# Four activation sums of the seven-product gate and up stages, moved from VectorE to GpSimd

### What does this kernel compute?

```python
D_MODEL = 1024
D_FF = 2816

def swiglu(h, w_gate, w_up, w_down):
    return (jax.nn.silu(h @ w_gate) * (h @ w_up)) @ w_down
...
    for layer in range(DEPTH):
        x = x + FFN_RES * swiglu(rms_norm(x, P['g_ffn1'][layer]), P['ffn1_w_gate'][layer], ...)
        ...   # mixer, cross-attention
        x = x + FFN_RES * swiglu(rms_norm(x, P['g_ffn2'][layer]), P['ffn2_w_gate'][layer], ...)
```

### What was edited?

The four sums of each stage are issued by GpSimd, in one run of t = 0 to 3, behind `pool_power` of the stage's norm. Their waits, operands and results are the same, and so is the place of `T_hi` in ScalarE's order and of `T_lo` in VectorE's. VectorE goes from the mean (`dve_mean`) to the rests and the spread without the sums between them.

```diff
-            def dve_t(self, dve, f, t):
+            def pool_t(self, pool, f):
+                for t in range(4):
+                    self.pool_sum(pool, f, t)
+
+            def pool_sum(self, pool, f, t):
 
                 b11, b12, b21, b22 = [Bf[:, 4 * i:4 * i + 4, h * TH:h * TH + TH] for i in range(2) for h in range(2)]
-                dve.wait_ge(t_b, KC * f + (4 if t == 0 else KC))
+                pool.wait_ge(t_b, KC * f + (4 if t == 0 else KC))
                 if t in (1, 3):
-                    dve.wait_ge(t_f, 4 * f + t)
+                    pool.wait_ge(t_f, 4 * f + t)
                 a, b, op = [(b12, b11, ALU.subtract), (b22, Tf[:, 0], ALU.add), (b22, b12, ALU.add),
                             (b21, Tf[:, 1], ALU.subtract)][t]
-                dve.tensor_tensor(Tf[:, t], a, b, op).then_inc(t_f, 1)
+                pool.tensor_tensor(Tf[:, t], a, b, op).then_inc(t_f, 1)
...
                 if first:
                     dve_mean(dve, r)
-                    self.dve_t(dve, f, 0)
-                    self.dve_t(dve, f, 1)
                 else:
-                    self.dve_t(dve, f, 0)
-                    self.dve_t(dve, f, 1)
                     dve_mean(dve, r)
-                    self.dve_t(dve, f, 2)
-                    self.dve_t(dve, f, 3)
                     self.dve_t_low(dve, f, 0)
                 self.dve_spread(dve, own, r)
                 gate(0)
                 if first:
                     dve_split(dve, ph, 0, 1, 2)
                     up(0)
-                    self.dve_t(dve, f, 2)
-                    self.dve_t(dve, f, 3)
                     self.dve_t_low(dve, f, 0)
                     self.dve_t_low(dve, f, 1)
...
             pool_power(pool, 0)
+            Q.pool_t(pool, 0)
             pool_chunks(pool, 1)
...
             pool_chunks(pool, 3)
+            Q.pool_t(pool, 1)
             pool_chunks(pool, 4)
+            Q.pool_t(pool, 2)
             pool_chunks(pool, 5)
...
             pool_chunks(pool, 7)
+            Q.pool_t(pool, 3)
             pool_final(pool, NRES)
```

### What did one profiled run look like?

How to read it: one execution, slowest core, us unless ns; L and a number is a source line. 1 busy time by engine, 2 the same in 40 slices (tenths; PEclk the granted TensorE clock), 3 DMA queues, 4 the chain that set the end, 5 groups by cost and what they waited for, 6 DMA issues and landing times.

```text
span 2506.6 us, 48981 instructions
## 1 busy us (share of the span) xinstructions
PE 2450.9 (98%) x20572; PEld 2390.0 (95%) x20572; DVE 1659.6 (66%) x2602; ACT 1125.8 (45%) x1646; POOL 176.2 (7%) x143
## 2 busy tenths in 40 slices
PE   8999999999999999999999999999899999999998
PEld 8999999988998999999999999999889999999998
DVE  7888434334686598853788843777746684888822
ACT  6555322234434555542555622444445353655622
POOL 0000000012200100000000000001111111000001
PEclk9999999999999999999999999999999999999999
DMA  5334324221676243342333332222325693333431
GB/s 138 101 106 115 98 76 120 73 78 43 203 234 212 85 118 101 96 116 83 86 108 101 109 102 79 69 69 65 109 69 147 193 315 111 101 102 101 110 97 46
DMA packets 476901, 281.06 MB, mean 112 GB/s; under 512 B 24940, under 2 KB 465005, under 8 KB 476707
## 3 DMA queue, kind: packets, MB, share of 16 engines
q1 hardware_dynamic: 449720, 230.83, 33.4%
q0 software_dynamic: 8704, 33.56, 3.6%
q10 hardware_dynamic: 18314, 14.45, 1.8%
HBM read 261.31 MB, written 17.69 MB: 111 GB/s over the span
## 4 chain that ended last, share of the span: by engine, by line
PE 86%; DVE 6%; ACT 4%; DMA 2%; issue 2%; POOL 0%; SPq 0%; ACTq 0%; DVEq 0%
PE ACC L484 14%; PE ACC L486 13%; PE ACC L485 13%; PE ACC L1126 8%; PE ACC L1125 8%; PE ACC L1127 8%; PE M L1125 2%; PE M L1126 2%; PE M L1127 2%; PE ACC L2981 1%; DVE w_lo L585 1%; DMA raw<-in_xa_w_v 1%; PE M L2206 1%; ACT w_hi L579 1%; ACT Bf L1234 1%
## 5 line engine op out<-in xcount | busy, mean ns | idle before, releaser
L585 DVE TENSOR_TENSOR w_lo<-raw,w_hi 128x1024 fp32r<-128x1024 f32 (+1 forms) x162 | 220.8, 1363 | 404.7 <-ACT w_hi L579 403.9
L579 ACT ACTIVATE w_hi<-raw 128x1024 fp32r<-128x1024 f32 (+1 forms) x162 | 189.5, 1170 | 534.9 <-PE ACC L486 527.1
L485 PE MATMUL ACC<-hid_lo,w_hi 128*128 128x260 f32 x1408 | 397.6, 282 | 0.0
L484 PE MATMUL ACC<-hid_hi,w_hi 128*128 128x260 f32 x1408 | 397.3, 282 | 0.0
L486 PE MATMUL ACC<-hid_hi,w_lo 128*128 128x260 f32 x1408 | 397.0, 282 | 0.0
L484 PE MATMUL ACC<-xg_hi,w_hi 128*128 128x260 f32 x1152 | 331.2, 287 | 3.1 <-DVE w_lo L600 2.4
L485 PE MATMUL ACC<-xg_lo,w_hi 128*128 128x260 f32 x1152 | 326.1, 283 | 0.0
L486 PE MATMUL ACC<-xg_hi,w_lo 128*128 128x260 f32 x1152 | 326.0, 283 | 0.0
L1125 PE MATMUL ACC<-T_hi,wq 128*128 128x260 f32 x1120 | 316.5, 283 | 0.0
L1126 PE MATMUL ACC<-T_lo,wq 128*128 128x260 f32 x1120 | 316.2, 282 | 0.0
L1127 PE MATMUL ACC<-T_hi,wq 128*128 128x260 f32 x1120 | 316.0, 282 | 0.0
(11 more groups left out here) (662 smaller groups left out, 6133.5 us busy)
## 6 DMA issues: line engine op xcount, KB each, us to landing
raw<-in_ffn_w_down SPq DMA_DIRECT2D x64, 704.0 KB, 4.6
wraw<-in_ffn_w_gate SPq DMA_DIRECT2D x80, 512.0 KB, 4.6
wraw<-in_ffn_w_up SPq DMA_DIRECT2D x80, 512.0 KB, 5.1
cache<-in_cache_mem_v POOLq DMA_DIRECT2D x16, 1024.0 KB, 8.6
raw<-in_gd_w_in SPq DMA_DIRECT2D x32, 512.0 KB, 4.1
raw<-in_ml_w_in SPq DMA_DIRECT2D x24, 512.0 KB, 3.9
cache<-in_cache_mem_k POOLq DMA_DIRECT2D x12, 1024.0 KB, 7.6
raw<-in_xa_w_q SPq DMA_DIRECT2D x16, 512.0 KB, 4.8
```

What stands on the lines that cost most here:

```text
L484: pe.matmul(out, wh, xh, start=begin, stop=False)
L485: pe.matmul(out, wh, xl, start=False, stop=False)
L579: act.activation(w_hi[:, j % 2, 0:n], raw[:, (j + d) % 4, 0:n], ACT.Copy).then_inc(w_hi_done, 1)
L585: dve.tensor_tensor(w_lo[:, j % 2, 0:n], raw[:, (j + d) % 4, 0:n], w_hi[:, j % 2, 0:n].bitcast(F32), ALU.subtract).then_inc(w_split, 1)
```

### What were the times without the change?

| what | value |
|---|---|
| median of 3 runs | 2503.51 us (2503.18 to 2505.39) |
| profiled execution, its own time | 2508.44 us |
| its span in the trace | 2506.6 us |
| PE, DVE, ACT, POOL busy | 98%, 66%, 45%, 7% of the span |
| chain that ended last | PE 86%, DVE 6%, ACT 4%, DMA 2%, POOL 0% |
| `Tf` on DVE (L1250), 16 of 128x1040 | 1.23 to 1.25 us each |
| `T_hi` on ACT (L1240), 16 | 1.06 to 1.08 us each |
| `rtok` power on POOL (L632), 8 | 1.18 to 2.12 us each |
| last stage: `w_hi` rounding (L579), first SiLU (L1342), on ACT | 1.04, 0.64 us |
| last stage: `rtok` power starts and takes | 2147.89 us, 2.12 us |
| last stage: TensorE's wait for it (L1324) | 0.74 us |

### What happened to the run time?

Run time stayed within half a per cent, up by 0.49%.

The changed kernel took 2519.73 us (median of 6 runs, 2515.53 to 2521.41), the kernel before 2505.41 us in the same comparison: ratio 1.0049, 95% interval 1.0033 to 1.0065, so it is slower by 8 to 16 us. (The ratio is the one on record for all executions, not the quotient of the two medians; these lie 14.3 us apart.) The profiled execution took 2518.89 us with a span of 2517.1 us; the span of before was 2506.6 us, in an execution of 2508.44 us, one of its longer ones.

What follows compares the result with a forecast made beforehand. TensorE, 98% busy, was taken as the bound: 6.6 us in three later stages and 2.8 us net in the first make +9.4 us, plus 1 us of clock, giving 2514 us, between 2508 and 2520.

Steps and rivals of the forecast that it cites:

- 9.4 us of TensorE's waits: TensorE at the four stage starts: 6.6 us in the three later stages plus 2.8 us net in the first.
- 1 us of clock: Whole kernel: longer TensorE waits may also cost some clock, for which 1 us was added.
- no slack at the fourth plain tile: Last stage before: the first up ends at 2155.88 and plain tile 3, which waits for it, begins at 2156.03.
- The three later stages at 6.6 us: Plain tile 3 starts 2.2 us late in each; the 0.74 us wait for the power only moves there.
- A sum was put at about 2.6 us: GpSimd, sum of 1040 elements: about 2.6 us, from an estimate of 2.35 to 2.65 us for 1024.
- The norm's power on GpSimd: Last stage: column sums end at 2143.1, the power takes up to 2.1 us, to about 2145.4; sums start behind it.
- ScalarE, held by its order, was the hold: Last stage: ScalarE rounds the third sum at 2154.3 instead of 2150.06, delaying weight rounding, table load, SiLU and the up.
- The first stage at 2.8 us net: Tile 3 starts about 5 us later; VectorE, without two sums behind the up, gives back TensorE's 2.27 us wait.
- sums of under 1.7 us: GpSimd, strongest way to the other side: third sum in time, earlier power gives 0.7 us in three stages, about 2501.5 us.

### Why was the prediction right?

The main cause: in the three later gate and up stages TensorE waits 3.0 us at the start of its fourth plain weight tile, where before it waited 0.7 us for the norm's power and nothing there. It waits for the first `up`, the VectorE product that frees that tile's PSUM bank. A sum takes 2.4 us on GpSimd instead of 1.24 on VectorE, and GpSimd's sums and VectorE's rests and weight splits wait for one another. With both consequences undone (ScalarE rounds the third sum after the SiLU, VectorE makes the first two rests after the up) the three waits were 0 and the kernel took 2508.38 us beside 2504.32 us before, a ratio whose interval includes 1 (0.9997 to 1.0028); with either one alone it stayed slower, 2520.73 and 2514.40 us.

The time forecast, 2514 us from a kernel of 2503.5 us, was 10.5 us more: 9.4 us of TensorE's waits and 1 us of clock. Measured were 2519.73 us, near the upper end of the range (2520), 14.3 us above the kernel before in the same comparison. The way was right and the waits nearly so; the clock was the term that was much too small. That the spans of the two profiled executions differ by just 10.5 us is luck, since the profiled execution of before was a long one (2508.44 us). The terms came out like this:

- That there was no slack at the fourth plain tile, and that time lost there is kept: right. Making the third sum twice lengthened the four waits by 8.7 us, and the kernel took 10.8 us more than the changed one.
- The three later stages at 6.6 us: right. The wait grew from 0.7 to 3.0 us in each, 6.8 us in all. Its parts were partly luck. A sum was put at about 2.6 us: it took 2.42 us undisturbed, but 3.45 for the third, which stood behind a VectorE rest. The norm's power on GpSimd, behind which the sums start, was put at up to 2.1 us: it took 1.19 us. The two errors cancelled: counted from the last update of the residual before the stage (`x`), the third sum ended 0.2 us before the forecast, the up 0.1 us, and the tile started 2.15 us late, where 2.2 were forecast.
- The step that failed, though it did not spoil the total, is that ScalarE, held by its order, was the hold. It was one of two. With ScalarE freed from that order the SiLU ended 3.4 us earlier and the wait stayed at 3.0 us, because VectorE's split of the weight tile stood behind the fourth sum, 3.42 us instead of 1.22. I had priced every VectorE instruction at its duration of before.
- The first stage at 2.8 us net (5 us later, less 2.27 us given back, is 2.7): too much. The power and the sums were quicker than forecast, so the wait grew from 2.12 us to 5.84 us and not by 5 us; that TensorE's wait of 2.27 us before its first seven-product block, behind that tile, would go was right. Net that is 1.45 us of waits. By the starts of the same instructions the stage lost 1.6 us, and between -0.3 and 2.1 us in the three runs that left this stage as the change made it.
- One microsecond of clock: too little. In the profiled execution, with equal waits, the second and third stage lost 3.7 us each and the last 2.2 us; the 1.5 us between them, twice, go with the lower granted clock (0.79 beside 1.00 over 8 us). Over all executions it is more. Four executions of the changed kernel had a mean granted clock of 0.988 to 0.991, and so had nine of the kernel before (of 24, in the other comparison): at the same clock the changed kernel took 6.8 to 9.5 us longer, about the 8.2 us by which its waits in the four stages are longer (14.8 us, before 6.6). What is left of the 14.3 us, some 6 us by this estimate, goes with the clock. It was lower where TensorE's waits before that tile were longer: 0.9915 on average in the kernel before, 0.9912 with both consequences undone, 0.9907 with the rests moved alone, 0.9885 in the changed kernel, 0.9884 with ScalarE's order changed alone, 0.9865 with the third sum made twice. The unchanged kernel alone ran from 2499.62 us at 0.994 to 2514.46 us at 0.988, so how much of the 6 us is the change and how much chance is not settled.
- That sums of under 1.7 us would turn the outcome round was not put to the test: no sum was under 2.38 us.

The Trainium skill, GPSIMD Engine Reference, Engine selection, says that GpSimd is about twice as slow as VectorE in elementwise operations with two inputs; the trace agrees, 2.42 beside 1.24 us.

### What carries over to other kernels?

Before moving work to an idle engine, price not only its duration there but who waits for it in a fixed order, and what the engine that is relieved still does at the same time: here VectorE gave up 19.8 us of sums and its busy time fell by only 8.2 us. Where two chains end together, undoing one may show nothing (here 2520.73 us, as slow as the changed kernel); undo both, and each alone. A bottleneck engine's idle time can cost more than its length when its clock falls behind it: 2.3 us of longer wait cost 3.7 us in two stages. And compare traces of like clock, or many executions, before a difference of a few microseconds is put down to the change.

### What did the runs show of the hardware?

GpSimd and VectorE did not merely slow each other; with two SBUF operands each, they took turns by whole instructions. A rest of 1.23 us that started 1.4 us before the end of a sum took 2.53 us, the sum behind it 3.45 us instead of 2.42, and a weight split of 1.22 us issued beside a sum that itself had stood behind a rest took 3.42 us. With the rests moved away the same sum took 2.45 us. So a long duration in these traces can be a wait: the profile counts it as busy time. VectorE's product of the gate with `R`, which reads one of its two operands from PSUM, took its usual 0.70 us beside the third sum (2160.33 us in the last stage). The Trainium skill, SBUF — State Buffer, Who interferes with whom, says that a VectorE instruction with two SBUF inputs contends with a GpSimd instruction that reads SBUF, and calls the port pair that they share an exclusive lock; the ends in this trace agree (the rest ended 1.1 us after the sum, the next sum 2.3 us after the rest).

GpSimd stood behind VectorE in the kernel before, too. The norm's power of 104x5 elements took 2.12 us there in the last stage, issued at 2147.89 beside a VectorE sum that ended at 2148.96, and 1.19 us with the sums gone from VectorE:

```profile
2147.73 1.23 DVE L1250 TENSOR_TENSOR Tf<-Bf 128x1040 f32<-128x1040 f32 x1
2147.89 2.12 POOL L632 TENSOR_TENSOR rtok<-msq,mhalf 104x5 f32<-104x5 f32 x1 [5.89 <-DVE msq L640]
2149.06 1.24 DVE L1250 TENSOR_TENSOR Tf<-Bf,Tf 128x1040 f32<-128x1040 f32 x1
```

The VectorE sum that followed was not lengthened (1.24 us), so with so small an instruction only GpSimd was held. A small GpSimd instruction that looks slow may only be standing behind VectorE.

Behind an idle time of 3.0 us TensorE's granted clock was lower in two of three stages of the changed kernel (0.79 over 8 us), and in all three when only ScalarE's order was changed (0.79 to 0.82); behind the waits of 1.2 to 1.7 us with the rests moved, the granted clock was 1.00 over the next 9.8 to 9.9 us in all three. In the first stage of the kernel before, a wait of 2.27 us was also followed by 0.79 over 8 us.
